# Eight adding transfers in the output projection of a layer, other buffers for them, and one tile's transposes inside the last product

**Profiler page.** One profiled execution on the slowest core, in us unless ns is written; L12 is line 12 of the kernel. 1 busy time (PEld: TensorE's weight loads), 2 busy tenths in 40 slices (PEclk: granted clock), 3 DMA queues, 4 the chain that ended last, 5 costly groups with the idle time before them and its releaser, 6 DMA issues.

```text
span 985.6 us, 12061 instructions
## 1 busy us (share of the span) xinstructions
PE 968.2 (98%) x4486; PEld 797.5 (81%) x4486; DVE 671.4 (68%) x885; ACT 524.6 (53%) x839; POOL 101.4 (10%) x138
## 2 busy tenths in 40 slices
PE   9999999999999898999999999999999999999998
PEld 7888888888877777887888888888888888888887
DVE  6767788786887579648797756775576676421745
ACT  6444545555545356636566656555663775441732
POOL 2020100100010013104010101010101000000400
PEclk9999999999999999999999999999999999999999
DMA  9664946749469884554957647482938164242122
GB/s 338 197 160 142 270 149 177 201 150 253 127 176 249 237 175 167 199 148 113 330 146 196 154 146 177 123 219 85 251 127 215 17 169 136 80 176 86 43 86 86
DMA packets 26924, 164.55 MB, mean 167 GB/s; under 512 B 3313, under 2 KB 4721, under 8 KB 8946
## 3 DMA queue, kind: packets, MB, share of 16 engines
q0 software_dynamic: 7776, 56.63, 29.5%
q1 hardware_dynamic: 19090, 107.16, 28.8%
HBM read 159.58 MB, written 4.19 MB: 166 GB/s over the span
## 4 chain that ended last, share of the span: by engine, by line
PE 87%; DVE 4%; DMA 4%; issue 3%; ACT 2%; POOL 0%; DVEq 0%; ACTq 0%
PE bank L2419 17%; PE bank L2422 17%; PE bank L2421 17%; PE bank L2325 6%; PE bank L2327 6%; PE bank L2326 6%; DMA raw<-in_slots 4%; DVE w_lo L1570 2%; PE bank L2476 1%; PE bank L2478 1%; PE bank L2477 1%; PE bank L2750 1%; PE bank L2732 1%; PE bank L2754 1%; PE bank L2452 1%
## 5 line engine op out<-in xcount | busy, mean ns | idle before, releaser
L1570 DVE TENSOR_TENSOR w_lo<-raw,w_hi 128x1024 fp32r<-128x1024 f32 x230 | 271.5, 1222 | 162.3 <-ACT w_hi L873 161.4
L2419 PE MATMUL bank<-w_hi,l_hi 128*128 128x512 f32 x784 | 316.8, 404 | 0.6 <-issue 0.5
L2422 PE MATMUL bank<-w_hi,l_lo 128*128 128x512 f32 x784 | 306.0, 390 | 0.0
L2421 PE MATMUL bank<-w_lo,l_hi 128*128 128x512 f32 x784 | 305.5, 390 | 0.0
L873 ACT ACTIVATE w_hi<-raw 128x1024 fp32r<-128x1024 f32 x230 | 230.5, 1054 | 109.8 <-DMA raw<-in_slots 60.6
L2419 PEld LDWEIGHTS bank<-w_hi,l_hi 128*128 128x128 f32 x784 | 147.3, 188 | 33.7 <-issue 2.6
L2422 PEld LDWEIGHTS bank<-w_hi,l_lo 128*128 128x128 f32 x784 | 147.1, 188 | 31.2
L2421 PEld LDWEIGHTS bank<-w_lo,l_hi 128*128 128x128 f32 x784 | 147.3, 188 | 30.4 <-issue 1.0
L700 POOL DMA_DIRECT2D raw<-in_slots x44 | 39.1, 969 | 465.8 <-DVE w_lo L1570 435.4
L1535 DVE TENSOR_TENSOR w_lo<-raw,w_hi 128x1024 fp32r<-128x1024 f32 x36 | 42.5, 1222 | 59.8 <-ACT w_hi L814 59.7
L814 ACT ACTIVATE w_hi<-raw 128x1024 fp32r<-128x1024 f32 x36 | 36.2, 1056 | 69.1 <-PE bank L2327 58.5
(11 more groups left out here) (258 smaller groups left out, 1343.5 us busy)
## 6 DMA issues: line engine op xcount, KB each, us to landing
raw<-in_slots SPq DMA_DIRECT2D x86, 1024.0 KB, 6.8
raw<-in_slots POOLq DMA_DIRECT2D x54, 1024.0 KB, 9.6
h<-in_x SPq DMA_DIRECT2D x8, 512.0 KB, 7.6
out<-h SPq DMA_DIRECT2D x4, 512.0 KB, 7.7
h<-out SPq DMA_DIRECT2D x4, 512.0 KB, 7.8
out<-h SPq DMA_DIRECT2D x7, 256.0 KB, 2.0
raw<-in_slots SPq DMA_DIRECT2D x2, 512.0 KB, 5.9
p_sb<-in_p SPq DMA_DIRECT2D x2, 512.0 KB, 9.4
```

The costliest lines, as they stand in the source:

```text
L1570: dve.tensor_tensor(w7_lo[:, ring(g), c], raw7[:, source(*STEPS[g]), c], w7_hi[:, ring(g), c].bitcast(F32), ALU.subtract).then_inc(w7_lo_r ...
L2419: pe.matmul(dst[:, :], left_hi, w7_hi[:, r, c], start=(first and k == 0), stop=False, skip_group_check=True)
L2421: pe.matmul(dst[:, :], left_hi, w7_lo[:, r, c], start=False, stop=False, skip_group_check=True)
L2422: done = pe.matmul(dst[:, :], left_lo, w7_hi[:, r, c], start=False, stop=(k == 3), skip_group_check=True)
```

**Timings so far.**

| what | value |
|---|---|
| median of 3 runs | 985.19 us (984.97 to 987.81) |
| profiled execution: its own time, its span | 987.35 us, 985.6 us |
| mean granted TensorE clock | 0.998 |
| TensorE (PE) busy | 968.2 us, 98% |
| VectorE (DVE) busy | 671.4 us, 68% |
| ScalarE (ACT) busy | 524.6 us, 53% |
| GpSimd (POOL) busy | 101.4 us, 10% |
| adding transfers' queue (software_dynamic) | 56.63 MB, 29.5% of 16 engines |
| other transfers' queue (hardware_dynamic) | 107.16 MB, 28.8% of 16 engines |

**Task.**

```python
def reference(x, p, pre_g, post_g, ple_g, w_ple, w_ple_gate, ...):
    h = x
    for i in range(DEPTH):                       # DEPTH = 2
        xn = rmsnorm(h, pre_g[i])
        if i % 2 == 0:
            y = conv_gmlp_mixer(...)             # 512 x 2048 features @ w_out (2048 x 1024)
        else:
            y = mlstm_mixer(...)
        h = h + rmsnorm(y, post_g[i])
        gate = jax.nn.sigmoid(rmsnorm(h, ple_g[i]) @ w_ple_gate[i])
        h = h + gate * (p[i] @ w_ple[i])
    return h
```

**Change tried.** In the output projection of layer 0, S6 is made by adding B22 to the buffer that holds S5 once S5 has been split, and S4 by adding B21 to it after that; S7 is made by adding B12 to the B22 block, which is loaded into the buffer that held B11. The blocks take other buffers, so the small arrays that lie over raw7 change places and odd-layer blocks swap BV and BA. The adding transfers are issued half by half. Preparations of left sides and of the correction out_c_make move among the steps; the residual of tiles 0 and 1 uses scaled[:, 1] for its product; transpose_x(0, 0) moves from the embedding's products to the middle of product (1, 4).

```diff
 def x_buffer(u):
-    return BX if u % 2 else BV
+    return BX if u % 2 else BV if u < LEAD else BA
 def a_buffer(u):
-    return BV if u == LEAD else BA
+    return BA if u <= LEAD else BV
 def source(u, p):
     if u >= OUT:
-        return {1: (BA, BZ), 6: (BA, BZ), 4: (BA, BZ), 2: (BX, BX)}.get(p, (BV, BY))[u - OUT]
+        return {5: (BZ, BV), 6: (BZ, BV), 4: (BZ, BV), 2: (BX, BX)}.get(p, (BA, BY))[u - OUT]
...
             out_block(0, B11, BA, out_x_in)
             sp.wait_ge(w7_lo_ready, split_done(u, 2))
-            out_block(1, B11, BZ, out_x_in)
+            out_block(0, B12, BZ, out_v_in[0])
             sp.wait_ge(w7_lo_ready, split_done(u, 7))
-            out_block(1, B12, BY, out_v_in)
+            out_block(1, B11, BY, out_x_in)
             sp.wait_ge(w7_lo_ready, split_done(u, 4))
-            out_block(0, B12, BV, out_v_in)
+            out_block(1, B12, BV, out_v_in[1])
+            sp.wait_ge(w7_lo_ready, split_done(OUT, 1))
+            out_block(0, B22, BA, out_x_in)
+            sp.wait_ge(w7_lo_ready, split_done(OUT + 1, 1))
+            out_block(1, B22, BY, out_x_in)
             sp.wait_ge(w7_lo_ready, split_done(OUT, 2))
             out_block(1, B21, BX, out_z_in)
-            sp.wait_ge(w7_lo_ready, split_done(OUT, 5))
-            out_block(0, B22, BV, out_y_in)
...
-            sp.wait_ge(w7_lo_ready, split_done(OUT + 1, 5))
-            out_block(1, B22, BY, out_y_in)
+            sp.wait_ge(tail_in, 16)
             sp.wait_ge(w7_lo_ready, split_done(OUT, 7))
             rows_load(0)
             sp.wait_ge(w7_lo_ready, split_done(OUT + 1, 7))
             load(0, wait=False)
-            sp.wait_ge(w7_lo_ready, split_done(OUT + 1, 4))
+            sp.wait_ge(w7_lo_ready, split_done(OUT, 4))
             load(1, wait=False)
...
         def out_sums():
-            x, v = (BA, BZ), (BV, BY)
-            pool.wait_ge(out_v_in, 32)
-            for h in range(2):
-                out_add(h, B11, v[h], out_added[5])
-            for h in range(2):
-                pool.wait_ge(w7_lo_ready, split_done(OUT + h, 1))
-                out_add(h, B12, x[h], out_added[6])
-            pool.wait_ge(out_added[6], 32)
-            for h in range(2):
-                out_add(h, B22, x[h], out_added[6])
-            for h in range(2):
+            for h, b in enumerate((BZ, BV)):
+                pool.wait_ge(out_v_in[h], 16)
+                out_add(h, B11, b, out_s5_in)
+            for h, b in enumerate((BZ, BV)):
+                pool.wait_ge(w7_lo_ready, split_done(OUT + h, 5))
+                out_add(h, B22, b, out_s6_in[h])
+            for h, (v, x) in enumerate(((BZ, BA), (BV, BY))):
                 pool.wait_ge(w7_lo_ready, split_done(OUT + h, 6))
-                out_add(h, B21, x[h], out_added[4])
-            for h in range(2):
+                out_add(h, B21, v, out_s4_in)
                 pool.wait_ge(w7_lo_ready, split_done(OUT + h, 3))
-                out_add(h, B12, v[h], out_s7_in[h])
+                out_add(h, B12, x, out_s7_in[h])
...
             lo7(OUT_STEP + 8)
             out_low(1, 7)
+            out_low(0, 4)
+            lo7(OUT_STEP + 9)
             out_c_make(0)
-            lo7(OUT_STEP + 9)
             out_c_make(1)
-            out_low(0, 4)
...
-            residual(0, 0)
+            residual(0, 0, scaled[:, 1])
             lo7(OUT_STEP + 13)
             out_d_make(0)
-            residual(0, 1)
             out_d_make(1)
+            residual(0, 1, scaled[:, 1])
             normalise(0, 0, g_ple)
             lo(0)
             normalise(1, 1, g_ple)
             lo(1)
+            dve.wait_ge(w7_lo_ready, split_done(OUT + 1, 4))
             residual(0, 2)
+            x_low(0, 0)
             residual(0, 3)
-            x_low(0, 0)
...
             if i == 15:
                 p_transposes(0)
+            if i == 26:
+                pe.wait_ge(dve_freed, 4)
+                transpose_x(0, 0)
...
                     if (nb, t) == (0, 1):
-                        pe.wait_ge(dve_freed, 4)
-                        transpose_x(0, 0)
-                    if (nb, t) == (0, 2):
                         transpose_x(0, 1)
```

More of the change, by code:

```diff
@@ L122, in source @@
     if p == 7 and u == LEAD:
-        return BA
+        return BV
     if u == 0:
@@ L270, in trunk @@
     x_hi, x_lo = region(Y_AT, ("x_hi", [P, KD, SEQ], F32R), ("x_lo", [P, KD, SEQ], F32R))
-    p_hi, p_sb, g_post, g_ple, tanh_g, gated = region(
+    p_hi, p_sb, tanh_g, gated, g_post, g_ple = region(
         R_AT, ("p_hi", [P, 2, SEQ], F32R), ("p_sb", [P, TILES, PLE], F32),
-        ("g_post", [P, D], F32), ("g_ple", [P, D], F32), ("tanh_g", [P, 2, SEQ], F32),
-        ("gated", [P, 2, SEQ], F32))
+        ("tanh_g", [P, 2, SEQ], F32), ("gated", [P, 2, SEQ], F32), ("g_post", [P, D], F32),
+        ("g_ple", [P, D], F32))
     p_lo_odd, y0_lo_end = region(W_AT + 8 * KB * SPARE_RING, ("p_lo_odd", [P, 2, SEQ], F32R),
@@ L427, in trunk @@
     g_spread = sem("g_spread")
-    p_in_sb = sem("p_in_sb")
-    out_x_in = sem("out_b11_in")
+    out_x_in = sem("out_b11_b22_in")
     out_z_in = sem("out_b21_in")
-    out_v_in = sem("out_b12_in")
-    out_y_in = sem("out_b22_in")
-    out_added = {p: sem(f"out_s{p}_in") for p in (5, 6, 4)}
+    out_v_in = [sem("out_b12_in0"), sem("out_b12_in1")]
+    out_s5_in = sem("out_s5_in")
+    out_s6_in = [sem("out_s6_in0"), sem("out_s6_in1")]
     out_s7_in = [sem("out_s7_in0"), sem("out_s7_in1")]
+    out_s4_in = sem("out_s4_in")
     out_sum = sem("out_left_sum")
@@ L580, in p_load @@
         def p_load(l):
-            sp.dma_start(p_sb[:, :, :], p_in[l].rearrange("(t q) c -> q t c", q=P)).then_inc(p_in_sb, 16)
+            sp.dma_start(p_sb[:, :, :], p_in[l].rearrange("(t q) c -> q t c", q=P)).then_inc(tail_in, 16)
         def rows_load(l):
@@ L630, in _ @@
         sp.wait_ge(scaled_ready, 4)
-        block_in(FIRST[1], B12, BV, a_in)
+        block_in(FIRST[1], B12, BA, a_in)
         load(4)
@@ L637, in _ @@
         sp.wait_ge(gated_ready, 8)
-        block_in(FIRST[1], B12, BA, v_raw_in)
+        block_in(FIRST[1], B12, BV, v_raw_in)
         sp.wait_ge(s6_added, 32)
@@ L764, in _ @@
         pool.wait_ge(a_in, 16 * LEAD)
-        add_in(LEAD, B11, BV, added_in[5])
+        add_in(LEAD, B11, BA, added_in[5])
         pool.wait_ge(w7_lo_ready, split_done(LEAD, 1))
@@ L785, in _ @@
         pool.wait_ge(v_raw_in, 32)
-        add_in(LEAD, B22, BA, added_in[7])
+        add_in(LEAD, B22, BV, added_in[7])
         for j in range(4):
@@ L847, in hi7 @@
                 if p == 3:
-                    act.wait_ge(out_y_in, 32)
-                if p in (5, 6, 4):
-                    act.wait_ge(out_added[p], 64 if p == 6 else 32)
+                    act.wait_ge(out_x_in, 64)
+                if p == 5:
+                    act.wait_ge(out_s5_in, 32)
+                if p == 6:
+                    act.wait_ge(out_s6_in[u - OUT], 16)
+                if p == 4:
+                    act.wait_ge(out_s4_in, 32)
                 if p == 7:
@@ L1081, in _ @@
                 if u == LAST[0]:
-                    if 1 <= k <= 4:
-                        out_high(*OUT_LEFTS[k - 1])
+                    if k in (1, 2, 3, 5):
+                        out_high(*OUT_LEFTS[(1, 2, 3, 5).index(k)])
                     if k == 6:
@@ L1145, in out_steps @@
             out_high(1, 7)
+            out_high(0, 4)
             hi7(OUT_STEP + 9)
-            out_high(0, 4)
             out_square(2, 0)
@@ L1164, in out_steps @@
             out_square(4, 0)
+            x_high(0, 0)
             out_square(4, 1)
@@ L1167, in out_steps @@
             ple_copy(0, 0, 1)
-            x_high(0, 0)
             ple_norm(0, 2)
             ple_copy(0, 1, 0)
+            x_high(1, 1)
             ple_copy(0, 1, 1)
@@ L1173, in out_steps @@
             ple_copy(0, 0, 2)
-            x_high(1, 1)
             ple_copy(0, 0, 3)
@@ L1851, in _ @@
                     if k == 1:
+                        out_low(0, 1)
+                    if k == 2:
                         out_less(0, 5)
[L1853 to L1856, removed]
                         out_low(0, 2)
                     if k == 3:
-                        out_less(0, 3)
                         out_low(0, 5)
+                        out_less(0, 7)
                     if k == 4:
+                        out_less(0, 6)
+                    if k == 5:
                         out_low(0, 6)
@@ L1873, in p_low, with residual @@
                                   ALU.subtract).then_inc(plo_ready, 1)
-        term = gated[:, :, :].rearrange("p a c -> p (a c)")
-        def residual(l, t):
+        def residual(l, t, term=gated[:, :, :].rearrange("p a c -> p (a c)")):
             dve.wait_ge(post_rstd, 4 * l + t + 1)
@@ L1903, in out_steps @@
             lo7(OUT_STEP + 2)
+            out_less(0, 3)
             mix_make(6)
@@ L1910, in out_steps @@
             out_low(1, 2)
-            out_less(1, 7)
             lo7(OUT_STEP + 5)
```

(12 more changed lines are left out.)

**Effect.** The edit hardly moved the run time (-0.3%).

The changed kernel takes 983.43 us (median of 14 runs, 981.95 to 985.01). The kernel before, in 14 runs beside it, takes 986.81 us. The ratio is 0.997, with a 95% interval of 0.9962 to 0.9978: about 3.4 us faster. The profiled execution took 984.6 us, and its span is 982.9 us, 2.7 us less than that of before.

What follows compares the result with a forecast made beforehand. The prediction took TensorE, busy 98% of the span, as the bound; the last S7 sum landing some 4.5 us earlier was to reach the end, 985.2 - 4.5 = 980.7 us, range 977.0 to 985.0.

Steps and rivals of the forecast that it cites:

- the 2.7 us wait at (0, 6): TensorE's wait in layer 0's output projection; should go, as S6 of the left half starts well before its use.
- S6 of the right half: Sum in layer 0's output projection; starts after the split of (1, 5), near 328 us, and lands near 337.
- the feared way to no gain: S6 of the right half lands after 343 us, (1, 6) and all sums behind it slip; time about 986 us.
- The last S7 sum: End of layer 0's adding transfers; three sums of 6.4 us from about 346 land it at 365, some 4.5 us earlier.
- VectorE's chain to the tile that (0, 4) needs: Behind the last S7: two splits, the residual, another split and the tile, in the old order, about 12 us.
- the gain reaches the end: After (0, 4) TensorE has no wait up to 420 us, so the 4.5 us carry through: 985.2 - 4.5 = 980.7 us.
- three sums following one another from 346 us: Adding transfers in layer 0's output projection: only three follow, about 6.4 us each, 346 + 3 x 6.4 = 365 us.
- a wait at (0, 4): TensorE's last wait in layer 0's output projection; product (0, 4) starts about 4.5 us earlier, some 2.5 us of wait left.

Runs made afterwards that it cites:

- the kernel before with eight transfers: The kernel before with one adding transfer in place of two for each S6 (B12 left out), all else in the old order: 978.34 us.
- the kernel with ten transfers: The changed kernel with a second adding transfer (B12) behind each S6, after a wait for B22, all else in the new order: 994.38 us.

**Why the prediction was right or wrong.**

The main cause of the measured 3.4 us: the output projection of layer 0 was held up by its adding transfers, and each S6 now takes one of them in place of two. With nothing but those two transfers, and the wait between them, left out of the kernel before, it took 978.34 us in place of 987.48; with two put back into the changed kernel, it took 994.38 us. The transfers saved are worth 9 to 11 us, and the new order in which the sums are made and issued takes 5 to 7 of them back. That the transposes of tile 0 stand inside the last product brought nothing: with them put back the kernel took 983.52 us.

Point by point, where (h, p) is product p of half h, (0, 4) the last but one, and S7 the sum that product 7 needs:

- The forecast that the 2.7 us wait at (0, 6) would go was right. TensorE passes from (1, 5) to (0, 6) without a wait. S6 of the right half was estimated to land near 337 us and landed at 336.90, so the feared way to no gain (S6 after 343 us) did not come about. With two transfers put back S6 landed at 348.30, and TensorE waited 5.52 us at (1, 6).
- The last S7 sum was forecast for 365 us, three sums after 346, and landed at 365.39 (369.58 before). From there VectorE's chain to the tile that (0, 4) needs was put at 12 us and took 11.7, so (0, 4) started 4.50 us earlier (377.06 in place of 381.56). The forecast was 4.5 us. That it fits so well is partly luck: this execution was already 0.44 us ahead at the start of the output projection, so the projection itself won 4.06 us up to (0, 4).
- The step that failed is the last one: "the gain reaches the end", with its sum of 985.2 - 4.5 us. Both terms were off. The gain was sized at 4.5 us and measured 3.4 (986.81 - 983.43). The kernel before was put at 985.19 us, the median of three runs; in 14 runs its median is 986.81. Of the 2.7 us between forecast and result 1.6 come from there and 1.1 from the gain.
- The forecast took the 4.5 us to the end because the kernel before has no wait behind (0, 4) up to 420 us, and gave no price to a slow clock behind the wait at (0, 4). In the two profiled executions that is the term that failed: a wait of 3.45 us was left (2.5 was forecast), and the matmuls behind it ran at half the clock for 5.6 us, where behind the old wait of 3.2 us they did so for 3.4 us. This cost 2.7 us after and 1.6 before, so 3.4 of the 4.5 us were left at 449 us. That the medians differ by 3.4 too is chance, as the spans of these two executions differ by 2.7.
- In other executions the missing 1.1 us is not explained by this, and its cause stays open. With the transposes put back, and the time the same, a wait of 3.42 us at (0, 4) was followed by a half clock as short as before, and the gain, counted from the start of the output projection, was still 4.4 us at 445 us; there the half clock came again in layer 1, with 0.72 granted from 450 to 456 us. And the mean granted clock of the changed kernel was no lower: 0.996 to 0.998 in its 14 executions, 0.9971 on average, against 0.993 to 0.998 and 0.9958 on average in the 26 executions of the kernel before that ran beside the experiments. As an estimate (twice the missing share of some 985 us) that is 5.6 us at the half clock with the change and 8.3 without, where the two profiled executions have more with it.
- The forecast of three sums following one another from 346 us was right as arithmetic, but took the crowding for granted. The crowding comes from the change itself. It issues the sums half by half, so S4 of the right half, whose block was split at 340.4 us, stands behind S7 of the left half until 346; the DMA share was 0.00 from 342 to 345 us. Then three transfers crowd, with a DMA share of 0.97 to 1.05 from 348 to 363 us. GpSimd issues the third only at 353.78, 4 us after its block was split, which is not shown to have cost anything, since the DMA engines were busy all that time. With both S4 issued before both S7 and all else as changed, the last S7 landed at 360.68 and the kernel took 979.71 us. Issuing half by half so gave back about 4 us of what the two transfers fewer had won (7.6 us under the kernel before, against 3.4).
- The forecast leaves a wait at (0, 4) because VectorE makes the tile for it only behind a residual and a split. That is half of the reason: with the tile made first the wait vanished there, the clock stayed up, and 3.9 us of wait came back at the transposes of tile 1 with a slow clock behind it; the time stayed (983.65 us). What ends late is the whole chain behind the last S7.

On the clock, the rows show 0.43 us between matmuls behind the wait at (0, 4) and 0.23 later, and a granted clock of 1.00 all through 339 to 399 us in the kernel before with eight transfers and in the changed kernel with both S4 first, neither of which waits at (0, 4). The Trainium skill says in "TensorE: Matmul & The Clock Gate", Part 1, that the throttled state is the default one and activity releases it, with 1.2 and 2.4 GHz as the two levels. The two distances agree with these two levels. The kernel with both S4 first was 4.2 us further ahead of the kernel before than the changed kernel (7.6 against 3.4 us), more than the wait of 3.45 us alone; up to 440 us its profile has 3.45 us of wait and 2.7 us lost to the half clock less than that of the changed kernel, and 1.0 us of wait more.

Still open, besides: in the profile of the changed kernel TensorE waited 0.7 us longer at 496 us than in that of the kernel before. This was seen in one execution only, and whether it is the change's was not tried.

**What to carry to other kernels.**

When sums are made by adding transfers on one queue, count the transfers between the first sum that is late and the last one that the critical chain needs, and look for stretches in which the DMA engines rest: an issue order that waits for a later split ahead of a ready one is an idle queue now and a crowd later. A wait on TensorE that a change shortens but does not remove can have a slow clock behind it. Its price is not to be taken from one profile: compare the granted clock of many executions. A forecast of a few us also needs a base of more than three runs; here the base alone was 1.6 us off. And when one place of a chain is relieved, follow the chain to its next meeting with TensorE before booking the gain.

**What the runs showed of the hardware.**

- At a full DMA share, adding transfers alone moved 208 GB/s (342 to 345 us in the kernel before with eight of them), while a stretch with a plain load among them moved 389 GB/s (327 to 333 us in the kernel before).
- GpSimd can be late with an adding transfer that is ready. In the changed kernel, with two under way, the third was issued at 353.78, 4.05 us after its block was split, where the first of the three had landed by 353.48. With both S4 first, where the issues stand 4.5 us or more apart, none was late. How many can be under way is not shown. In the kernel before three went out between 292.27 and 294.27, yet the second transfer for S6 of the right half, behind that of the left half at 317.38 and with that one alone under way, went only here:

```profile
327.74 0.87 POOL L735 DMA_DIRECT2D raw<-in_slots  x1 [9.47 <-issue]
```

- The clock fell during or behind waits of rather different length. The granted clock over 6 us was 0.56 at a wait of 3.45 us, 0.72 at one of 3.21, and 0.78 and 0.72 in the kernel with ten transfers at waits of 2.2 and 2.8 us; behind the wait of 2.7 us at (0, 6) in the kernel before it stayed at 1.00. Behind a wait of 2.05 us in layer 1 it stayed at 1.00 in the kernel before, and behind one of 2.06 us at the same place it was 0.72 with the transposes put back.
